# Flat If blocks instead of nested ones behind the last sorted expert unit, and a wait for five stores moved to the stage before

**Profile.** One profiled execution on the slowest core, in us unless ns is written; L12 is line 12 of the kernel. 1 busy time (PEld: TensorE's weight loads), 2 busy tenths in 40 slices (PEclk: granted clock), 3 DMA queues, 4 the chain that ended last, 5 costly groups with the idle time before them and its releaser, 6 DMA issues. The chain is left out here.

```text
span 1459.9 us, 15528 instructions
## 1 busy us (share of the span) xinstructions
PE 1327.9 (91%) x5966; PEld 782.4 (54%) x5966; DVE 564.4 (39%) x1298; ACT 298.3 (20%) x607; POOL 79.6 (5%) x138
## 2 busy tenths in 40 slices
PE   3899999788999899989999999999995699999865
PEld 2455555465567778667777655555444344433322
DVE  5230577478222335335544432011486311111117
ACT  2201454243122333411111210000011011111112
POOL 0000000000000000000000000000300122222100
PEclk9999999899999899999999999999996799999987
DMA  9533225111200101012111112720618499999955
GB/s 375 194 144 115 66 108 202 58 20 33 81 9 30 64 6 64 1 66 73 44 44 44 34 54 110 229 65 22 270 44 352 181 392 421 359 417 418 420 196 213
DMA packets 60477, 220.38 MB, mean 151 GB/s; under 512 B 21838, under 2 KB 30606, under 8 KB 42990
## 3 DMA queue, kind: packets, MB, share of 16 engines
q1 hardware_dynamic: 54206, 207.77, 37.6%
q0 software_dynamic: 6048, 10.50, 1.9%
q10 hardware_dynamic: 144, 1.05, 0.2%
HBM read 211.52 MB, written 19.31 MB: 158 GB/s over the span
## 5 line engine op out<-in xcount | busy, mean ns | idle before, releaser
L2639 PE MATMUL bank<-ew,xgT 128*64 128x512 f32 (+1 forms) x544 | 155.5, 623 | 14.7 <-issue 8.3
L501 PE MATMUL bank<-hT,ring 128*128 128x512 f32 x320 | 165.3, 598 | 0.0
L1647 PE MATMUL bank<-hT,w_ab 128*128 128x512 f32 x256 | 131.1, 594 | 0.8 <-issue 0.8
L2639 PEld LDWEIGHTS bank<-ew,xgT 128*64 128x64 f32 (+1 forms) x544 | 57.1, 156 | 109.9 <-issue 109.9
L502 PEld LDWEIGHTS bank<-hT,ring 128*128 128x128 f32 x320 | 60.8, 190 | 76.5 <-issue 76.5
L928 PE MATMUL bank<-hT,ring 128*128 128x512 f32 x192 | 98.6, 595 | 2.2 <-DVE yA L1445 2.2
L1648 PEld LDWEIGHTS bank<-hT,w_ab 128*128 128x128 f32 x256 | 48.6, 190 | 61.2 <-issue 61.2
L2654 PE MATMUL bank<-ew,hidT 128*64 128x512 f32 (+1 forms) x272 | 76.3, 597 | 1.3 <-ACT hidT L2718 0.6
L2084 PE MATMUL bank<-w_out,mT 128*128 128x512 f32 x160 | 70.9, 604 | 2.2 <-PEq L1580 2.2
L2785 DVE SCALAR_TENSOR_TENSOR uh<-uh,bank 128x256 f32<-128x256 f32 x21 | 8.9, 422 | 162.1 <-ACT uh L2724 162.1
L1762 PE MATMUL bank<-hT,w_c 128*128 128x512 f32 x128 | 65.5, 594 | 0.0
(11 more groups left out here) (453 smaller groups left out, 2107.4 us busy)
## 6 DMA issues: line engine op xcount, KB each, us to landing
ew<-in_experts SPq DMA_DIRECT2D x102, 1024.0 KB, 17.4
ring<-in_blocks SPq DMA_DIRECT2D x10, 2048.0 KB, 8.4
mhalf<-in_mods SPq DMA_DIRECT2D x16, 1024.0 KB, 4.9
w_ab<-in_merge SPq DMA_DIRECT2D x16, 768.0 KB, 4.4
mstage<-in_mods SPq DMA_DIRECT2D x3, 2048.0 KB, 18.9
w_c<-in_merge SPq DMA_DIRECT2D x8, 768.0 KB, 4.4
yt<-expert_rows SPq DMA_DIRECT2D x5, 1024.0 KB, 11.2
w_out<-in_w_out SPq DMA_DIRECT2D x1, 4096.0 KB, 12.1
```

The source lines that it names most:

```text
L501: pe.matmul(lat[:, :], w, hT[:, k, P:T], start=(k == 0), stop=(k == KD - 1))
L1647: pe.matmul(bank[5][:, :], w[:, k, :], hT[:, k, P:T], start=(k == 0), stop=(k == KD - 1))
L2639: mm = pe.matmul(bank[2 + n % 2][hs, :], xgT[:, n % 2, k, hs], ew1[w][k // 4][:, 512 * (k % 4):512 * (k % 4) + 512], start=(k == 0), stop= ...
```

**Old kernel.**

| | us |
|---|---|
| median of 3 runs | 1461.36 (1459.98 to 1461.65) |
| the profiled execution's own time | 1461.65 |
| its span in the trace | 1459.9 |
| PE busy | 1327.9 (91%) |
| DVE busy | 564.4 (39%) |
| ACT busy | 298.3 (20%) |
| POOL busy | 79.6 (5%) |

**Task.**

```python
def hier_moe(h, p):
    lg = (h @ p['w_rg'] + p['b_rg']).astype(f32)
    p_grp = jnp.max(jax.nn.softmax(lg, axis=-1), axis=-1, keepdims=True)
    g_sel = jnp.argmax(lg, axis=-1)
    le = (h @ p['w_re'] + p['b_re']).astype(f32).reshape(bsz, t, N_GROUPS, E_PER_GROUP)
    le_sel = jnp.einsum('btge,btg->bte', le, jax.nn.one_hot(g_sel, N_GROUPS, dtype=f32))
    top_v, top_i = lax.top_k(le_sel, TOP_K)
    w_top = jax.nn.softmax(top_v, axis=-1) * p_grp
    e_idx = g_sel[..., None] * E_PER_GROUP + top_i
    gate = jnp.einsum('btk,btke->bte', w_top, jax.nn.one_hot(e_idx, N_EXPERTS, dtype=f32))
    hid = jax.nn.silu(jnp.einsum('btd,edf->btef', h, p['w_e1'])) * jnp.einsum('btd,edf->btef', h, p['w_e3'])
    return jnp.einsum('btef,efd->btd', hid * gate[..., None], p['w_e2'])
```

**Change tried.** The diff does two things. In `out`, SyncE now waits at the end of its program until all five stores of h2 have landed; GpSimd's wait for the same stores in `route` is taken out. In `experts`, the further units no longer stand one inside the other: on every engine a Python loop lays down the Ifs of all ten units one behind another, so an engine evaluates each of them, also when the units don't run. TensorE and ScalarE have their one If of a unit split in two, with the guarded steps for the next units between them. The work of a unit that runs, its waits and its order on each engine are as before.

```diff
--- before.py
+++ after.py
@@ -2073,6 +2073,8 @@
                         load_first(sp, A["experts"][2 + h], 2 + h)
                 sp.wait_ge(v8.sem, v8.after("h21", t))
                 sp.dma_start(h2d[t * P:t * P + P, :], h2[:, t % 3, :]).then_inc(sent8[t % 3], 16)
+            for x in range(3):
+                sp.wait_ge(sent8[x], 16 * len(range(x, NT, 3)))
 
         @block.tensor
         def _(pe):
@@ -2304,8 +2306,6 @@
             for x in range(2):
                 pool.memset(xg[x][:], 0.0).then_inc(zeroed, 1)
             pool.wait_ge(zeroed, 2)
-            for x in range(3):
-                pool.wait_ge(sent8[x], 16 * len(range(x, NT, 3)))
             pool.wait_ge(v9.sem, v9.after("idx"))
             for x in range(2):
                 pool.indirect_dma_start(xg[x][:], None, h2d, bass.IndirectOffsetOnAxis(idx[:, 0, unit_at(x):unit_at(x) + 1], 0),
@@ -2531,17 +2531,10 @@
         units = sp.value_load(extra[0:1, 0:1], min_val=0, max_val=NXH)
         extra_loads(load_first, "f1", NP)
         sorted_loads(load_second, "f2", NP - 1)
-
-        def rest(n):
-            with sp.If(on(units, n)):
-                if n + 1 < NU:
-                    extra_loads(load_first, "f1", n + 1)
-                extra_loads(load_second, "f2", n)
-                if n + 1 < NU:
-                    rest(n + 1)
-                sp.nop()
-
-        rest(NP)
+        for n in range(NP, NU):
+            if n + 1 < NU:
+                extra_loads(load_first, "f1", n + 1)
+            extra_loads(load_second, "f2", n)
 
     def pool_units(pool):
         def prepare(n):
@@ -2580,20 +2573,15 @@
             scatter(n)
         for n in range(NP - 2, NP):
             pool.wait_ge(scattered[n % 2], in2(n))
-
-        def rest(n):
+        for n in range(NP, NU):
+            if n + 4 < NU:
+                with pool.If(on(units, n + 4)):
+                    prepare(n + 4)
+                    pool.nop()
             with pool.If(on(units, n)):
-                if n + 4 < NU:
-                    with pool.If(on(units, n + 4)):
-                        prepare(n + 4)
-                        pool.nop()
                 scatter(n)
                 pool.wait_ge(scattered[n % 2], in2(n))
-                if n + 1 < NU:
-                    rest(n + 1)
                 pool.nop()
-
-        rest(NP)
 
     def pe_units(pe):
         def xT(n):
@@ -2688,21 +2676,18 @@
         hT_(NP - 1)
         xT_if(NP + 1)
         ffn2(NP - 1)
-
-        def rest(n):
+        for n in range(NP, NU):
+            ffn1_if(n + 1)
             with pe.If(on(units, n)):
-                ffn1_if(n + 1)
                 hT_(n)
-                xT_if(n + 2)
-                with pe.If(units > 2 * (n - NP) + 1):
-                    second_ready(n, 1)
-                    pe.nop()
+                pe.nop()
+            xT_if(n + 2)
+            with pe.If(units > 2 * (n - NP) + 1):
+                second_ready(n, 1)
+                pe.nop()
+            with pe.If(on(units, n)):
                 ffn2(n, 1)
-                if n + 1 < NU:
-                    rest(n + 1)
                 pe.nop()
-
-        rest(NP)
 
     def act_units(act):
         def x_(n):
@@ -2759,18 +2744,15 @@
         h_(NP - 1)
         x_if(NP + 1)
         y_(NP - 1)
-
-        def rest(n):
+        for n in range(NP, NU):
+            tanh_if(n + 1)
             with act.If(on(units, n)):
-                tanh_if(n + 1)
                 h_(n)
-                x_if(n + 2)
+                act.nop()
+            x_if(n + 2)
+            with act.If(on(units, n)):
                 y_(n)
-                if n + 1 < NU:
-                    rest(n + 1)
                 act.nop()
-
-        rest(NP)
 
     def dve_units(dve):
         def x_(n):
@@ -2820,17 +2802,12 @@
         hid_if(NP)
         x_if(NP + 1)
         y_(NP - 1)
-
-        def rest(n):
+        for n in range(NP, NU):
+            hid_if(n + 1)
+            x_if(n + 2)
             with dve.If(on(units, n)):
-                hid_if(n + 1)
-                x_if(n + 2)
                 y_(n)
-                if n + 1 < NU:
-                    rest(n + 1)
                 dve.nop()
-
-        rest(NP)
 
     with nc.Block("experts", no_gpsimd_drain=True) as block:
         @block.sync
```

**Outcome.** The kernel now needs 0.6% more time.

| | before | after |
|---|---|---|
| median, us | 1460.56 (5 runs, 1459.92 to 1461.65) | 1468.73 (5 runs, 1466.58 to 1470.08) |
| span of the profiled execution, us | 1459.9 | 1468.6 |
| PE busy, us | 1327.9 | 1329.3 |
| instructions in the trace | 15528 | 15681 |

The ratio is 1.006, with a 95% interval from 1.0045 to 1.0076: the change costs about 8 us. Sixteen further runs of the kernel after, without runs of the kernel before beside them, took 1465.68 to 1472.48 us. The engines do the same work. The instructions that came on are 153 branches: 50 on TensorE, 33 each on ScalarE and SyncE, 23 on VectorE and 14 on GpSimd.

The account below looks back on a forecast made before the run. Both edits were taken to lie on the path that sets the end, with DMA engines 98% busy behind the routing. 1461.4 + 2 (store wait) + 2.5 (Ifs) gave about 1466 us, 8 times in 10 between 1462 and 1475.

Parts of the forecast that it names:

- The wait for the stores: End of `out`: SyncE sees the last store land late, `route` starts some 2 us later, nothing absorbs it: +2 us.
- GpSimd's Ifs behind its last scatter: Before `final`: GpSimd evaluates 14 false Ifs after its last scatter has landed, at an assumed 0.1 us each: +1.4 us.
- TensorE's Ifs: Before `final`: about 50 false Ifs from its last multiply's end, 0.1 us each, arriving about 0.5 us after the old meeting.
- The term for all Ifs: End of `experts`, before `final`: the false Ifs of GpSimd and TensorE, code loading included, put at +2.5 us.
- Loading of the code that is passed over: TensorE skipping nine units' instructions before `final`: where that costs instruction loading, it is several us late.
- The rival, by which nothing would change: Store lands before TensorE is done, false If under 0.05 us, far jump spared: stays at 1461 us; within 0.2%: 0.2.

**Why the prediction named the right direction and put the size too low.**

The change made the kernel 8.2 us slower, 1460.56 to 1468.73 us. The main cause is TensorE's sequencer, the part of the engine that runs its branches: in the flat layout it evaluates 50 false Ifs of units that don't run, each a compare-and-branch of 208 ns that as a rule starts 0.27 us after the one before. So it reaches the meeting of the engines at 1427.0, where it had been there 4 us ahead of GpSimd. With the nest put back on TensorE alone, the way from the last scatter to the first load of the last stage fell from 8.59 to 4.09 us, and the whole kernel took 1464.58 us. The smaller cause is the moved wait, 1.9 us with that half alone.

**The wait for the stores, forecast at +2 us: right in size and path, with a second cost that was not foreseen.** The argument was that the last store stands behind 6 MB of weight loads and lands some 2 us after the meeting would have been. In the trace after, the first load of the routing stage comes 2.51 us behind TensorE's last product instead of 0.40. With this half alone the kernel took 1462.11 against 1460.22 us. The 2 us had been put together from 1 us of bytes and 1 us of completion; in the trace after the last packet of the store ends at 1115.5 and SyncE's wait at 1115.8, so the completion took 0.3 us, and the bytes went on 1.3 us past 1114.2, where the first load would have been issued. It was also said that the weight-bound stage behind would not take the shift back, and it doesn't: the bulk of the weights is issued at the end of the first unit's first products, which hang on the routing chain, and from there to their last packet it takes 247.4 us before and 247.3 after. What was not foreseen is that these first products take 9.55 us instead of 8.90, since the granted clock is at 0.50 for the first 5.0 us of them instead of 3.7. They come behind the routing, where TensorE has little to do (in the trace after 4.54 us busy in the 13 us from 1130). That they are slower is so in all three traces with the wait moved (9.44 to 9.66 us, against 8.90 to 8.97 without); why the clock comes back later is not shown.

**GpSimd's Ifs behind its last scatter, forecast at +1.4 us: right in kind, 0.7 us too low, and not what sets the end.** It evaluates 14 of them, at 45 ns and one every 0.15 us rather than the assumed 0.1; with TensorE nested, the way from the last scatter to the last stage is 2.1 us longer than in the kernel before. In the changed kernel GpSimd's last branch starts at 1422.4, and TensorE's at 1426.7, so TensorE's lateness covers it.

**TensorE's Ifs: the step that failed.** The term for all Ifs was +2.5 us, 1.4 of it GpSimd's. TensorE was put 0.5 us late, which GpSimd's Ifs would have covered, and the 1.1 us above 1.4 stood for a chance that code loading makes it later. Measured, the way from the last scatter to the first load of the last stage grew by 6.6 us, from 1.95 to 8.59; with the flat Ifs alone, the wait put back, it is 8.62 us and the kernel took 1467.13 us. The count of 50 was right. Two things were not. Each was put at 0.1 us; it is 0.27 us, and with four slower ones among them the 50 start over 14.0 us (1412.66 to 1426.68). And they were said to begin when the last product ends; they begin when it starts (the product at 1412.59, the first branch at 1412.66). The second error hid 3.6 us of the first. The two together give an arrival at 1427.0, 6.3 us behind the 1420.7 at which the meeting would have been in this execution (the end of the last scatter, 1418.73, plus the old 1.95). The price could have been read before the change: the kernel before runs the same kind of branch. Of one of TensorE's Ifs its source view has 65 ns where the body runs and 219 ns where it is jumped over (the third, of 328 ns, belongs to the unit that runs and also holds a wait for a weight load):

```profile
L2676 PEldq COMPARE_BRANCH  x3: 65/219/328, 1387.8 to 1406.4; - x3
```

The Trainium skill, in "Advanced Engine Details and Errata", section "Control Flow Timing", gives about 108 ns for a compare-and-branch; the traces here have 208 ns on TensorE, 45 ns on GpSimd and 56 ns on VectorE, and the measured values decide.

**Loading of the code that is passed over, held out as a chance of several us: small in the flat layout.** 48 false Ifs around a single nop, added to the kernel before, took 12.6 us, at 202 to 249 ns each, and made the kernel 1470.86 us; so the code between the branches isn't what costs. Four of the flat layout's 50 branches took 320 to 419 ns instead of 208, 0.7 us more in all, and each is followed 1.0 to 1.2 us later by a load of 16 KB of code on the queue that the DMA view calls "q8 instruction". In the nested layout the loading shows: the one long jump on TensorE over the nine units takes 3.67 us, and the trace before has one code load of 16 KB inside it, from 1411.99 to 1413.30. The DMA view of 1411.9 to 1413.4 counts it:

```profile
q8 instruction: 1, 0.02, 5.4%
```

Four traces have such a jump. In each of them the code load starts 1.03 to 1.06 us after the jump and the jump ends 1.32 to 1.35 us after the load, so that its length follows the load's: 3.33, 3.47, 3.62 and 3.67 us for loads of 0.96, 1.10, 1.21 and 1.31 us. The jump waits for code, then, and not for the products beside it. The Trainium skill, in "Runtime: NRT & Kernel Launch", section "Instruction fetch mechanics", says that fetching ahead is sequential and that a jump out of the fetched window waits for its target. The trace agrees in the nested layout, with the 3.67 us. These 3.67 us cost nothing there, because the jump runs beside the last product, 3.65 us long, and ends 4 us ahead of the meeting.

**The rival, by which nothing would change:** it wanted the last store to land before TensorE is done, and in the kernel before it lands 8.1 us after its issue at 1108.95, some 2 us behind TensorE's last product. It wanted a false If to cost under 0.05 us, which holds for the branch's own 45 ns on GpSimd, but not for the 0.15 us from one to the next, nor for TensorE at all. The far jump that the flat layout spares is real, but was hidden already.

The sum forecast a loss of 2 + 2.5 us, and 8.2 were measured. Since it set out from 1461.4 us, where the five runs of the kernel before have a median of 1460.56, its 1466 us lie only 2.7 us under the measured median. The error is in the term for the Ifs. The pieces read from the traces, 2.1 us for the meeting, 0.65 for the clock and 6.6 for the Ifs, are 9.4 us, 1.2 more than the medians show, and single executions differ by that much.

**What to carry to other kernels.**

A guard that is false still costs its engine's sequencer a branch, and what counts is the engine that comes last to the next meeting: count the guards each engine passes after its last work, multiply by the pitch of its branches in the trace, and compare with the slack to the meeting. Nest optional units so that the first one absent leaves them all in one jump, at least on the engine with the most guards. A wait moved from an engine that has time to the end of a stage makes every engine wait, and a store issued behind a queue of large loads can land late, as the one here, 8.1 us after its issue.

**What the runs showed of the hardware that had not been expected.**

- A false If takes 202 to 218 ns on TensorE as a rule and starts the next about 0.27 us later; one whose body runs takes 65 to 93 ns there. On GpSimd and ScalarE it is 45 ns and 0.15 us from one to the next, on VectorE 56 ns and 0.18 us.
- TensorE's branches run beside the products already issued: the 50 false ones began 0.07 us after the start of a run of products of 3.65 us.
- One long jump on TensorE, over the code of nine units, took 3.33 to 3.67 us in four traces: 1.0 us until a load of 16 KB of code starts, the load itself, and 1.3 us from its end to the end of the jump.
- A start of the first products that comes about 2 us later, behind a stretch in which TensorE had little to do, kept the granted clock at 0.50 for 1.3 us longer into them, and they took 0.65 us more.
